# A diffusion backbone layer on 8 cores: whole turns of the S5 recurrence on ScalarE, its angles two pairs ahead, C tables and inner kernel by four groups, weight casts moved from the DFT stage to the S5 stage

**Trace summary.** One profiled execution on the slowest core, in us unless ns is written; L12 is line 12 of the kernel. 1 busy time (PEld: TensorE's weight loads), 2 busy tenths in 40 slices (PEclk: granted clock), 3 DMA queues, 4 the chain that ended last, 5 costly groups with the idle time before them and its releaser, 6 DMA issues.

```text
span 2654.4 us, 28311 instructions; the slowest of 8 cores (2520.3 to 2654.4 us)
## 1 busy us (share of the span) xinstructions
PE 1279.0 (48%) x8263; PEld 753.4 (28%) x8263; DVE 1257.3 (47%) x1806; ACT 724.6 (27%) x1451; POOL 1020.8 (38%) x1202
## 2 busy tenths in 40 slices
PE   4945665858001220104457667410778887876000
PEld 0312222434000210003323333200555555654000
DVE  0112222536599788885145666530233343334445
ACT  0022323525101211002223333200534444543222
POOL 0012222200399234442134444446354544544343
PEclk9967877868555555556777788755888898988555
DMA  8576667793100023334535555201578774443998
GB/s 246 178 130 126 114 121 137 87 124 64 23 0 0 1 32 56 55 64 87 167 98 177 179 179 164 87 1 35 185 250 278 291 250 162 158 145 121 313 327 311
DMA packets 135328, 366.46 MB, mean 138 GB/s; under 512 B 41575, under 2 KB 51957, under 8 KB 128396
## 3 DMA queue, kind: packets, MB, share of 16 engines
q1 hardware_dynamic: 72268, 220.83, 25.7%
q0 software_dynamic: 51392, 130.71, 23.7%
q10 hardware_dynamic: 11520, 13.11, 1.6%
HBM read 371.28 MB, written 171.11 MB: 204 GB/s over the span
## 4 chain that ended last, share of the span: by engine, by line
PE 30%; DVE 25%; issue 11%; DMA 11%; ACT 8%; POOL 6%; another core or an unknown queue 4%; SPq 2%; DVEq 1%; POOLq 0%; ACTq 0%
PE ps L1675 6%; PE ps L1382 5%; PE ps L638 4%; DMA arena<-o_scr 4%; DMA fT_scr<-arena 3%; ACT arena L1708 3%; PE ps L1688 3%; DVE arena L1151 3%; POOL slot_scr L1357 2%; PE ps L422 2%; PE ps L646 2%; DVE arena L1158 2%; PE ps L1663 1%; ACT arena L544 1%
## 5 line engine op out<-in xcount | busy, mean ns | idle before, releaser
L1708 ACT ACTIVATE arena<-ps,arena 128x256 bf16<-128x256 bf16 x504 | 236.7, 575 | 374.4 <-remote 306.2
L1675 PE MATMUL ps<-arena 128*128 128x256 bf16 x2016 | 260.6, 287 | 37.2 <-issue 22.1
L1637 POOL DMA_INDIRECT o_scr<-arena x126 | 126.8, 1007 | 260.2 <-DVE arena L1746 219.3
L1675 PEld LDWEIGHTS ps<-arena 128*128 128x128 bf16 x2016 | 202.9, 103 | 84.0 <-issue 51.9
L1732 DVE TENSOR_TENSOR arena<-arena,ps 128x512 bf16<-128x512 f32 x63 | 43.3, 688 | 381.1 <-ACT arena L1718 244.4
L1746 DVE SCALAR_TENSOR_TENSOR arena<-ps,arena 128x512 f32<-128x512 f32 x252 | 172.5, 743 | 5.0 <-remote 3.7
L1382 PE MATMUL ps<-arena 128*128 128x512 bf16 x512 | 162.7, 488 | 5.7 <-DVE arena L1500 5.6
L611 POOL TENSOR_TENSOR arena<-arena 128x1024 bf16<-128x1024 bf16 (+1 forms) x40 | 65.8, 1644 | 253.2 <-DVE arena L587 252.9
L1688 PE MATMUL ps<-arena 128*128 128x512 bf16 x504 | 142.0, 405 | 42.8 <-issue 41.2
L1629 POOL DMA_INDIRECT arena<-xs_scr,arena x126 | 129.8, 1030 | 47.9 <-issue 33.2
L638 PE MATMUL ps<-arena 128*128 128x512 bf16 (+1 forms) x320 | 111.1, 523 | 49.5 <-POOL arena L611 38.7
(11 more groups left out here) (265 smaller groups left out, 3069.2 us busy)
## 6 DMA issues: line engine op xcount, KB each, us to landing
arena<-wb_scr SPq DMA_DIRECT2D x32, 1536.0 KB, 11.0
arena<-x SPq DMA_DIRECT2D x64, 512.0 KB, 4.6
arena<-o_scr SPq DMA_DIRECT2D x64, 512.0 KB, 7.9
wb_scr<-w_gate POOLq DMA_DIRECT2D x32, 512.0 KB, 9.5
wb_scr<-w_up POOLq DMA_DIRECT2D x32, 512.0 KB, 9.7
wb_scr<-w_down POOLq DMA_DIRECT2D x32, 512.0 KB, 9.4
x_scr<-arena SPq DMA_DIRECT2D x32, 512.0 KB, 5.5
arena<-x_scr SPq DMA_DIRECT2D x32, 512.0 KB, 9.7
```

The lines of the kernel that those rows point to most:

```text
L1637: e.indirect_dma_start(out=o_scr, out_offset=bass.IndirectOffsetOnAxis(ap=outi[:, 2 * i + h:2 * i + h + 1], axis=0), in_=ob[b][:, h, :], i ...
L1675: m = e.matmul(PS(bank, 256, fb * 256), lhsT=w[b][:, kc, fb * 128:(fb + 1) * 128], rhs=xT[i % 2][:, kc, :], start=(kc == 0), stop=(kc == 7))
L1708: m = e.activation(out=xT[i % 2][:, kc, :], in_=xp[:, kc, :], func=AF.Identity, scale=vecs[:, 4, kc:kc + 1], bias=vecs[:, 5, kc:kc + 1])
```

**Timings so far.**

| | us |
|---|---|
| median of three runs | 2651.39 (2635.05 to 2651.95) |
| the profiled execution, its own time | 2656.0 |
| its span, slowest core (core 3) | 2654.4 |
| spans of cores 0 to 3 | 2630.0, 2650.7, 2610.7, 2654.4 |
| spans of cores 4 to 7 | 2534.5, 2526.2, 2520.3, 2528.3 |
| busy on core 3: PE, DVE, ACT, POOL | 1279.0, 1257.3, 724.6, 1020.8 |
| stages on core 3, to | 137 (1), 491 (2), 669 (3), 1300 (4), 1869 (5), 2654 (6) |

**Reference program.**

```python
def s5_discretize(lam_re, lam_im, b_re, b_im, log_step):
    dt = jnp.exp(log_step.astype(f32))[:, None]
    mag = jnp.exp(lr * dt)
    abar_re, abar_im = mag * jnp.cos(li * dt), mag * jnp.sin(li * dt)
...
def s5_scan(u, disc, h0_re, h0_im, reverse):
    bu_re = jnp.einsum('lbgh,gph->lbgp', u, bbar_re)
    bu_im = jnp.einsum('lbgh,gph->lbgp', u, bbar_im)
...
    _, _, h_re, h_im = lax.associative_scan(
        _linear_recurrence_combine, (a_re, a_im, bu_re, bu_im), reverse=reverse, axis=0)
...
            yd = (jnp.einsum('lbgp,ghp->lbgh', h_re, lp["c_re"][d])
                  - jnp.einsum('lbgp,ghp->lbgh', h_im, lp["c_im"][d]))

def fourier_mixer(v, w_four):
    vg = v.reshape(b, l, FOURIER_GROUPS, FOURIER_GROUP).astype(jnp.float32)
    f = jnp.fft.fft2(vg, axes=(1, 3), norm="ortho").real.astype(v.dtype)
    return jnp.einsum('blgc,gcd->blgd', f, w_four).reshape(b, l, D_FOURIER)

def mixer_output(y_s5, u, v, lp):
    y = jax.nn.gelu(y_s5 + D * u)
    y = y * jax.nn.sigmoid(y @ lp["s5_w_glu"])
    f = fourier_mixer(v, lp["fourier_w"])
    merged = jnp.concatenate([rms_norm(y, ...), rms_norm(f, ...)], axis=-1)
    return merged @ lp["w_out"]
...
        x = x + g1 * mixer_output(y_x, u_x, v_x, lp)
        x = x + g2 * hmoe(modulate(rms_norm(x, lp["norm2_g"]), sh2, sc2), lp)
```

**Patch.**

1. The casts 40 to 63 leave stage 3. POOL issues them at the start of stage 4, once the last parameter is in place (`prm_rdy` 4), ahead of Gam.
2. Cim is stored with its sign changed, in the copy out of PSUM that DVE does anyway, so `outer` has no sign change (L979 goes) and `conj` picks add or subtract. `outer` now does four groups; POOL makes both C tables of the same four groups in turn and signals each four (`gam_rdy` 1 to 8), DVE likewise for the third B table (`ph_rdy` 3 to 10), and PE's inner kernel waits quad by quad. Angle and cosine tables `T` move behind the others so that MK may overlay them later; DVE and ACT wait for the whole of Gam before the fifth quad.
3. The cast to int32 goes. ACT finds the whole turns: it adds 12582912 to the product and takes it off again (`whole_turns`, two instructions of 128x272 and one of 128x544), and DVE's `turns` becomes two scalar_tensor_tensor of 128x272 that multiply and subtract. It no longer waits for its own end.
4. The angles are two pairs ahead, with three buffers each for cosine and sine. In a step DVE first turns pair n + 1 back, then makes the angles of n + 2, then scans n.

The core of the diff:

```diff
         def p3_pool(e):
-            for k in range(40, 64):
-                expert_bf16(e, k)
             phase_end(e, 3)
...
+            def whole_turns(n):
+                if n >= 1:
+                    e.wait_ge(S("turn_rdy"), n)
+                for gi in range(2):
+                    q(e.activation(out=tw_r[:, gi, :], in_=jrow, func=AF.Identity, scale=u16[:, 2 * n + gi:2 * n + gi + 1], bias=small[:, 2:3]))
+                q.sync()
+                e.activation(out=tw_r, in_=tw_r, func=AF.Identity, bias=small[:, 3:4]).then_inc(S("whole_rdy"), 1)
+
+            whole_turns(0)
             for n in range(16):
-                b = n % 2
+                b = n % 3
                 e.wait_ge(S("turn_rdy"), n + 1)
-                if n >= 2:
-                    e.wait_ge(S("xc_rdy"), n - 1)
+                if n >= 3:
+                    e.wait_ge(S("xc_rdy"), n - 2)
                 q(e.activation(out=tw_c[b], in_=tw_f, func=AF.Abs))
...
+                if n + 1 < 16:
+                    whole_turns(n + 1)
...
             e.wait_ge(S("phiT_rdy"), 16)
-            e.wait_ge(S("ph_rdy"), 3)
-            e.wait_ge(S("gam_rdy"), 2)
 
             for g4 in range(8):
                 if g4 >= 2:
                     e.wait_ge(S("mt_rdy"), g4 - 1)
                     e.wait_ge(S("mk_rdy"), g4 - 1)
+                e.wait_ge(S("ph_rdy"), 3 + g4)
+                e.wait_ge(S("gam_rdy"), g4 + 1)
...
-                if neg_im:
-                    q(e.tensor_scalar(out=tmp[0], in0=xib, scalar1=-1.0, scalar2=None, op0=ALU.mult))
-                    q.sync()
-                    q(tt(out=tmp[0], in0=tmp[0], in1=wrb, op=ALU.mult))
...
-            e.tensor_copy(out=Cim.rearrange("p g h -> p (g h)"), in_=PS(1)).then_inc(S("prm_rdy"), 1)
+            e.tensor_scalar(out=Cim.rearrange("p g h -> p (g h)"), in0=PS(1), scalar1=-1.0, scalar2=None, op0=ALU.mult).then_inc(S("prm_rdy"), 1)
...
             e.wait_ge(S("phiT_mm"), 16)
-            outer(e, q, ph, WRe, WIm, W["wre"], W["wim"], Bre, Bim, ("ph_rdy", 3))
+            for gq in range(8):
+                outer(e, q, ph, WRe, WIm, W["wre"], W["wim"], Bre, Bim, gq).then_inc(S("ph_rdy"), 1)
+                e.wait_ge(S("ph_rdy"), 3 + gq)
...
             def turns(n):
 
-                q(tt(out=va[n % 2][0], in0=u16[:, 2 * n:2 * n + 2].unsqueeze(2).to_broadcast([128, 2, NC]), in1=jb, op=ALU.mult))
-                q.sync()
-                q(e.tensor_copy(out=tw_i, in_=va[n % 2][0]))
-                q.sync()
+                e.wait_ge(S("whole_rdy"), n + 1)
                 if n >= 1:
                     e.wait_ge(S("tws_rdy"), n)
-                tt(out=tw_f, in0=va[n % 2][0], in1=tw_i, op=ALU.subtract).then_inc(S("turn_rdy"), 1)
-                e.wait_ge(S("turn_rdy"), n + 1)
+                for gi in range(2):
+                    m = e.scalar_tensor_tensor(out=tw_f[:, gi, :], in0=kidx[:, NK:NK + NC], scalar=u16[:, 2 * n + gi:2 * n + gi + 1], in1=tw_r[:, gi, :],
+                                               op0=ALU.mult, op1=ALU.subtract)
+                m.then_inc(S("turn_rdy"), 1)
...
             turns(0)
+            turns(1)
             turned_back(0)
             for n in range(16):
                 if n + 1 < 16:
-                    turns(n + 1)
                     turned_back(n + 1)
+                if n + 2 < 16:
+                    turns(n + 2)
                 scans(n)
...
         def p4_pool(e, q):
+            e.wait_ge(S("prm_rdy"), 4)
+            for k in range(40, 64):
+                expert_bf16(e, k)
             e.wait_ge(S("prm_vec"), 4)
-            e.wait_ge(S("prm_rdy"), 4)
             pre, pim = T["CS"], T["ANG"]
-            outer(e, q, (PG1, PG2), GamRe[:, :, 0, :], GamIm[:, :, 0, :], pre[:, :, 0:8], pim[:, :, 0:8], Cre, Cim, ("gam_rdy", 1), neg_im=True)
-            outer(e, q, (PG1, PG2), GamRe[:, :, 1, :], GamIm[:, :, 1, :], pre[:, :, 8:16], pim[:, :, 8:16], Cre, Cim, ("gam_rdy", 2), neg_im=True)
+            for gq in range(8):
+                q(outer(e, q, (PG1, PG2), GamRe[:, :, 0, :], GamIm[:, :, 0, :], pre[:, :, 0:8], pim[:, :, 0:8], Cre, Cim, gq, conj=True))
+                q.sync()
+                outer(e, q, (PG1, PG2), GamRe[:, :, 1, :], GamIm[:, :, 1, :], pre[:, :, 8:16], pim[:, :, 8:16], Cre, Cim, gq,
+                      conj=True).then_inc(S("gam_rdy"), 1)
+                e.wait_ge(S("gam_rdy"), gq + 1)
```

**Estimate beforehand.** The prediction took DMA shared with the casts to stall the DFT stage and DVE to bound S5. From 2656.0 us, -42.5 + 3 - 2 - 3 - 74.5 - 1 = -120 gave 2536, 2531 from the median; it took 2534, range 2510 to 2568.

**Effect.** Change in run time: -3.9%.

The changed kernel takes 2547.98 us (median of 4 runs, 2540.12 to 2671.89), the kernel before beside it 2651.67. The ratio is 0.9613, with a 95% interval of 0.9563 to 0.9663: about 103 us less. The forecast was 2534 us with a range of 2510 to 2568. Executions in which one half of the chip was held back are in the medians and spans of times but left out of every ratio. The profiled execution took 2555.5 us, with a span of 2554.0 on core 3, against 2654.4 before.

The account below looks back on a forecast made before the run.

Parts of the forecast that it names:

- Casts: DFT stage: with the casts moved out, the wait for the fT_scr DMA goes, -42.5 us; their new place costs nothing.
- Rival 3: DFT stage stays as long, earlier casts still being in the queues: +42 us, 2576; chance 0.06.
- C tables: S5 stage tables: four groups at a time and no sign change, +3 us, bounds -9 and +7.
- Now some 81 fall into the first two tables: S5 tables: 81 POOL tensor_tensor instructions at 0.83 us each, 67 us, end DVE's first two tables 7 us later.
- rival 2: S5 tables: the sign change did hold DVE up, so its removal frees 13 us: 2518; chance 0.09.
- One POOL instruction does not hold DVE up: S5 tables: inside POOL's sign change of 1.74 us, DVE's multiply falls back to 0.91 us.
- Inner kernel: PE's first two quads run under the third table, so DVE's 2.25 us wait goes: -2 us.
- Start of the recurrence: Inner kernel to first scans: 14 us or a little less instead of 16.6, -3 us, bounds -5 and 0.
- A step of the recurrence: One pair takes 12.37 us against 17.68; 14 steps give -74.5 us, and the last, without angles, -1.
- The 11.47 us stay: Recurrence step: turning back, scans and turning forward keep their 11.47 us of the old 17.68.
- Rival 1: Recurrence: POOL holds up the turning back, 2 us more per step, 14 steps, +28 us: 2562; chance 0.14.
- Rival 4: Expert stage: less rest for PE lowers its granted clock; 120 us are lost at 0.71; chance 0.02.

Follow-up runs that it names:

- e1: Changed kernel with casts 40 to 63 issued at the start of the DFT stage again: 2587.8 us, ratio 0.9749.
- e4: Changed kernel with the front half's two subtractions issued after the next pair's turning back: loop 182.0 us instead of 197.9; timed again, ratios 0.9542 and 0.9511.
- e7: Changed kernel with turns(n + 2) ahead of turned_back(n + 1) instead of behind it: loop 212.4 us, ratio 0.9645.
- e6: Changed kernel with the angles one pair ahead as before, whole turns still on ACT: 2594.43 us, ratio 0.9785.
- e2: Kernel before with only the recurrence's part of the change: 2593.66 us, ratio 0.9792.
- e3: Kernel before with only the sign change moved into the copy of Cim: 2663.86 us, ratio 1.0038.

**Why the forecast was right, and where it missed.**

**Casts: right.** The tiles are 3.29 us apart, the stall is gone, and e1 shows both the price in the old place and that the new place is free. Rival 3 is out. That -43.7 comes so near -42.5 is partly core 3's: the mean over the cores is -40.

**C tables: the sum about right, the reasoning wrong in one step.** The step that failed is "Now some 81 fall into the first two tables: ... so these end 7 us later". I had counted POOL's instructions beside the first two tables and the third, and left out the 21 us of small instructions ahead of them, where POOL is already at work. 21 of the 96 fall there and only 76 into the tables. The tables stay at 139.7 us, DVE's mean in them is 124.56/97 = 1.28 us and not the 1.37 that was to show, and the delay appears ahead of them (+5.3). With the third table's -4.5 the sum is +1, where +3 was forecast. That the sign change's removal frees 13 us (rival 2) is ruled out by its removal alone: ratio 1.0038, and DVE's four stretches 0.9 us longer. The prediction's "One POOL instruction does not hold DVE up" is too strong all the same. In all 14 places of the core's trace where a DVE instruction of 128x512 stood beside a sign change, the first to start inside it took 0.91 or 1.09 us for 0.69, and the sign change itself 1.74 where it takes 1.49 while DVE waits:

```profile
862.25 1.49 POOL L979 TENSOR_SCALAR arena<-arena 128x512 f32<-128x512 f32 x1 [0.16 <-POOL arena L976]
```

**Inner kernel: right.** -2.4 by the step from 37.6 to 35.2 in the third table's stretch, against -2.

**Start of the recurrence: over-estimated.** -0.4 for -3. ACT's whole turns take 1.12 + 0.75 us, within the 2.1 of the sum, and DVE's two waits for ACT, 2.16 and 5.38 us, are near the 2.1 and 5.1 (3.5 + 1.6) that it has for them:

```profile
889.48 0.92 DVE L1149 SCALAR_TENSOR_TENSOR arena<-arena 128x272 f32<-128x272 f32 x2 [2.16 <-ACT arena L868]
895.78 0.91 DVE L1149 SCALAR_TENSOR_TENSOR arena<-arena 128x272 f32<-128x272 f32 x2 [5.38 <-ACT arena L868]
896.61 5.13 DVE L1162 TENSOR_TENSOR arena<-ps,arena 128x544 f32<-128x544 f32 x8
901.66 2.14 DVE L1149 SCALAR_TENSOR_TENSOR arena<-arena 128x272 f32<-128x272 f32 x2
```

The last row is turns(2) beside POOL's first input sums, 2.14 us where 0.8 was put. That is 1.3 of the 2.6 us that were missing. ACT's longer waits and DVE's turns are 0.6, and the rest is the sum itself: its terms add up to 14.7, not to "14 or a little less".

**A step of the recurrence: the mechanism right, its size off.** The term that failed is "The 11.47 us stay". The angles' instructions and the wait went, and the two new ones cost 0.82 us where 0.9 was put. But the two writes of the front half do not stay: they take 2.36 us instead of 1.29, so the 11.47 became 12.53. The prediction saw that POOL's hold would move, and asked whether L1142 (now L1162) would bear it; it did not ask about the instruction ahead of that. Step 13.35 instead of 12.37: 14 us in all. The order of front half and turning back in e4 gives 12.22, and e7, where a second instruction meets POOL, 14.40.

Which DVE instruction bears a write of POOL's is not simply the next one that reads SBUF alone. In e6 and e7 L1149 stands behind the front half as L1124 did before, and the front half still takes 2.38 us; L1149 bears POOL's other write. The kernel before has both cases itself, in its last two pairs, 14 and 15:

```profile
1210.22 1.29 DVE L1162 TENSOR_TENSOR arena<-arena 64x512 bf16<-64x512 f32 x2
1211.43 3.59 DVE L1151 TENSOR_TENSOR_SCAN arena<-arena 128x272 f32<-128x272 f32 x4
...
1219.00 2.36 DVE L1162 TENSOR_TENSOR arena<-arena 64x512 bf16<-64x512 f32 x2
```

In the traces of before, after, e2, e6 and e7, on all eight cores, the front half takes 1.29 us wherever L1124 or a scan follows at once, and 2.36 to 2.39 wherever the turning back, L1149 or, as in the row at 1219.00, nothing follows. Why is open: no run tells what lets the second subtraction pass. But that last row was there before the change, and it has the step's missing microsecond.

**Rival 1** (the turning back held up, 28 us): no; 0.704 us an instruction. The hold landed once a step, on L1182, at half of that price. **Rival 4** (a lower clock in the expert stage): 0.87 for 0.89 on core 3, with a stage 10 us longer there and 10 us shorter on core 0. It is no effect of the change that these runs can tell. Of the prediction's own signs of being wrong none came: the step stays under 13.5 us, the expert stage within 2% of 567, and in the recurrence DVE waits for POOL only twice, for the last pair's turning forward and behind that pair (1.2 and 1.4 us).

The total came out 2548 - 2534 = 14 us above the forecast, and the recurrence's term has 13.5 of it. On core 3 the other misses up to there (+3 at the start, -3 in the tables, -1 in the DFT stage, +1 in the powers) nearly cancel. That the two numbers fit so closely is partly chance: over the eight cores the DFT stage brings 3 less than forecast, and the rows outside the change move by more than that. The forecast is within its range because the range was wide enough for a cost that it did not see.

**What to carry to other kernels.**

When an instruction is taken away from beside another engine that takes turns with it, ask which instruction now stands there, including the one ahead of it: here the hold moved forward, onto the front half, and went away only where DVE read PSUM during POOL's whole write. Look at the ends of a loop in the trace of before, where the neighbours already differ. Put DVE's PSUM-reading instructions where POOL writes, and count POOL's tensor_tensor instructions, not its busy time: taking 28 us off POOL while leaving 96 of them changed nothing. Transfers that nobody waits for belong where the path uses no DMA, however long they take.

**What the runs showed of the hardware.**

The turn-taking is coarser than a slowdown: beside one POOL tensor_tensor as a rule one DVE instruction is stretched, by 0.7 to 1.1 us whatever its own size. A 128x32 addition goes from 0.19 to 0.98 us, a 128x512 multiply from 0.69 to 1.55, a 64x512 subtraction from 0.68 to 1.76, a 128x272 scan from 0.69 to 1.78, and the pair of scalar_tensor_tensor from 0.90 to 1.91. A cast with its one operand in SBUF is stretched too: L1126 of the kernel before takes 1.33 us beside POOL's L1215, and with POOL idle

```profile
939.29 0.44 DVE L1126 CAST arena<-arena 128x544 int32<-128x544 f32 x1
```

DVE tensor_tensor instructions with one operand in PSUM kept 0.70 us beside POOL, and POOL's own write shrank from 1.72 to 1.27. The Trainium skill ("SBUF — State Buffer", Who interferes with whom) has a DVE instruction with at most one SBUF input, outside the two-port modes, free of GpSimd's contention; e4's step agrees with it in both directions. The same section of the Trainium skill lets a GpSimd instruction that reads SBUF contend with a DVE instruction of two SBUF inputs. For POOL's tensor_scalar the trace agrees, but the price is small: 0.22 or 0.40 us for a DVE instruction that began inside it, and with 16 of them gone (e3) DVE's four stretches together became no shorter (232.5 us on core 5, where the kernel before has 231.6).

What stays open: how far a scan can be kept clear of POOL's two input sums. Two of the four scans of a step bear them (1.78 us each instead of 0.70), so about 2.1 us a step are left there in both versions. An order that puts these sums beside the turning back was not tried.
